# Thirteen row slots instead of fourteen, and a sixth w_q block kept on the chip

**Profile.** One profiled execution on the slowest core, in us unless ns is written; L12 is line 12 of the kernel. 1 busy time (PEld: TensorE's weight loads), 2 busy tenths in 40 slices (PEclk: granted clock), 3 DMA queues, 4 the chain that ended last, 5 costly groups with the idle time before them and its releaser, 6 DMA issues.

```text
span 1890.6 us, 19324 instructions
## 1 busy us (share of the span) xinstructions
PE 1560.9 (83%) x6495; PEld 850.4 (45%) x6495; DVE 1410.5 (75%) x3307; ACT 398.7 (21%) x988; POOL 1072.8 (57%) x1178
## 2 busy tenths in 40 slices
PE   7897878878885987958576888565789999999996
PEld 4583345624563334436323557233344444444442
DVE  1369777897979656987988659998996655666666
ACT  2430134103411013321021221244561000000000
POOL 0124555576663566764465535577777666566663
PEclk9999879997998997978777569799899999999999
DMA  7669989999999999999898979899999999999997
GB/s 297 250 238 396 410 302 409 410 396 367 409 410 361 368 410 383 409 393 371 309 398 304 345 286 403 303 381 409 392 383 409 409 410 409 411 409 409 409 409 300
DMA packets 202851, 703.53 MB, mean 372 GB/s; under 512 B 24672, under 2 KB 32544, under 8 KB 201728
## 3 DMA queue, kind: packets, MB, share of 16 engines
q0 software_dynamic: 168752, 621.23, 84.1%
q1 hardware_dynamic: 31600, 78.15, 11.0%
q10 hardware_dynamic: 2400, 2.92, 0.4%
HBM read 693.44 MB, written 8.77 MB: 371 GB/s over the span
## 4 chain that ended last, share of the span: by engine, by line
PE 49%; DVE 22%; DMA 16%; POOL 6%; issue 3%; ACT 3%; SPq 0%; DVEq 0%; ACTq 0%; POOLq 0%
PE F L1255 22%; DVE rows L2098 9%; PE F L1137 5%; DMA rows<-in_u,eidx 4%; POOL rows L812 4%; DMA rows<-in_v,pair_idx 4%; DMA arena<-in_w_q 3%; PE F L886 3%; PE acc L1210 3%; PE F L1099 3%; POOL rows L822 2%; PE F L1060 2%; DVE arena L2067 1%; DVE arena L1939 1%; DVE arena L1931 1%
## 5 line engine op out<-in xcount | busy, mean ns | idle before, releaser
L2098 DVE CUSTOM_DVE_ANT_0 rows<-rows,xps 128x1024 f32<-128x1024 f32 x640 | 755.6, 1216 | 142.4 <-DMA rows<-in_u,eidx 137.0
L812 POOL DMA_INDIRECT rows<-in_u,eidx x640 | 612.0, 956 | 413.2 <-DVE dots L2098 161.2
L1255 PE MATMUL F<-rows,arena 128*128 128x512 f32 x1024 | 440.4, 592 | 2.6 <-DMA rows<-in_v 2.5
L822 POOL DMA_INDIRECT rows<-in_v,pair_idx x256 | 251.4, 982 | 179.9 <-DVE dots L2098 67.8
L1255 PEld LDWEIGHTS F<-rows,arena 128*128 128x128 f32 x1024 | 194.2, 190 | 248.7 <-issue 235.6
L1210 PE MATMUL acc<-rows,spread_w 128*32 128x512 f32 x1024 | 225.6, 658 | 42.8 <-DMA rows<-in_v,pair_idx 42.7
L2081 DVE SCALAR_TENSOR_TENSOR acc<-rows,dots,acc 128x1024 f32<-128x1024 f32 x127 | 163.6, 1288 | 93.4 <-DMA rows<-in_v,eidx 87.4
L1137 PE MATMUL F<-arena 128*128 128x128 f32 x1104 | 141.8, 290 | 27.8 <-DMA arena<-in_w_q 27.7
L886 PE MATMUL F<-arena 128*128 128x512 f32 (+1 forms) x288 | 129.1, 579 | 38.1 <-ACT arena L1400 20.9
L829 POOL DMA_INDIRECT rows<-in_v,eidx x128 | 121.8, 951 | 68.2 <-PE F L1255 42.7
L1137 PEld LDWEIGHTS F<-arena 128*128 128x128 f32 x1104 | 135.5, 202 | 40.4 <-issue 19.5
(11 more groups left out here) (300 smaller groups left out, 1639.8 us busy)
## 6 DMA issues: line engine op xcount, KB each, us to landing
rows<-in_v POOLq DMA_DIRECT2D x128, 512.0 KB, 11.6
arena<-in_w_q SPq DMA_DIRECT2D x49, 512.0 KB, 8.6
arena<-in_w_in SPq DMA_DIRECT2D x40, 512.0 KB, 7.0
rows<-in_u,eidx POOLq DMA_INDIRECT x640, 10.1
rows<-in_w_in POOLq DMA_DIRECT2D x4, 2048.0 KB, 12.5
rows<-in_w_q POOLq DMA_DIRECT2D x11, 512.0 KB, 15.2
arena<-in_w_o SPq DMA_DIRECT2D x8, 512.0 KB, 7.2
rows<-in_v,pair_idx POOLq DMA_INDIRECT x256, 7.9
```

The lines of the kernel that those rows point to most:

```text
L812: nc.gpsimd.indirect_dma_start(row_slot[place % SLOTS], None, a["u"], bass.IndirectOffsetOnAxis(eidx[:, EIDX_OF[t], pick:pick + 1], 0)).th ...
L822: nc.gpsimd.indirect_dma_start(row_slot[place % SLOTS], None, a["v"], bass.IndirectOffsetOnAxis(pair_idx[:, t, item:item + 1], 0)).then_in ...
L1255: last = mm(F[2 * j + half][:, :], dense[j][:, n, :], row_slot[place % SLOTS][:, 512 * half:512 * half + 512], start=False, stop=(n == KEY ...
L2098: v.tensor_tensor_reduce(row_slot[place % SLOTS], row_slot[place % SLOTS], xps[:, :], 1.0, 0.0, ALU.mult, ALU.add, dots[:, t, pick:pick + ...
```

**Starting point.**

| what | value |
|---|---|
| median of 3 runs | 1900.16 us (1895.27 to 1901.28) |
| profiled execution | 1892.38 us, span 1890.6 us |
| busy: TensorE (PE), VectorE (DVE), GpSimd (POOL), ScalarE (ACT) | 83%, 75%, 57%, 21% of the span |
| moved by DMA | 703.53 MB, mean 372 GB/s |
| share of the software queue (row gathers, v blocks) | 621.23 MB |
| chain of waits, by engine | PE 49%, DVE 22%, DMA 16%, POOL 6% |
| chain of waits, lines with w_q | PE query (L1137) 5%, w_q transfers into the arena 3% |
| final pass over v (L1255) on the chain | 22% |

**Reference program.**

```python
D_MODEL = 1024; PEER_HEADS = 8; PEER_N_KEYS = 128; PEER_DK = 256; PEER_TOPK = 16

h = x + mixer_output(ret_o, gate, mla_lat, gn_w, w_uv, w_o)
h = h + peer_ffn(rms_norm(h, ln2_w), w_q, sub_keys, u_tab, v_tab)
y = rms_norm(h, lnf_w)

def one_block(xb):                      # inside peer_ffn
    q = (xb @ w_q).reshape(blk, PEER_HEADS, 2, PEER_DK // 2)        # w_q: 1024 x 2048
    s = jnp.einsum('thpd,hpnd->thpn', q, sub_keys)
    top_s, top_i = lax.top_k(s, PEER_TOPK)
    ...
    best_s, best_j = lax.top_k(cand, PEER_TOPK)
    expert = jnp.take_along_axis(cand_idx, best_j, axis=-1)         # 128 rows for each token
    g = jax.nn.softmax(best_s.astype(jnp.float32), axis=-1).astype(xb.dtype)
    u = jnp.take(u_tab, expert, axis=0)
    a = jax.nn.gelu(jnp.einsum('td,thkd->thk', xb, u), approximate=False) * g
    v = jnp.take(v_tab, expert, axis=0)
    return jnp.einsum('thk,thkd->td', a, v)
```

**Modification.** One row slot goes (SLOTS 14 to 13), and its room in the on-chip memory takes a sixth kept block of w_q (Q_KEPT 5 to 6). HELD, worked out from the two, goes from 11 to 10. The values of the first tile (v_all), which lay in the slot that is gone, move to a half of spread_w that is free at that time. The tables of rows between steps stay as they are.

```diff
-SLOTS = 14
-Q_KEPT = 5
+SLOTS = 13
+Q_KEPT = 6
 HELD = min(SLOTS, HP - Q_KEPT)
...
         kdec = (spread_w[:, 0, 0:512], wv(R + 4096, 512))
...
-        v_all = fr(13312, 512)
+        v_all = spread_w[:, 0, 512:1024]
```

**Forecast.** The prediction took the DMA engines to bound the kernel up to the final pass. It summed -5.1 us for fewer loads and +4 us for hiatuses to about -1 us, giving 1899 us, with a range of 1889 to 1912 us.

**After the run.** New time over old: 1.0041, so close to no change.

The changed kernel takes 1904.46 us in the median of 17 runs (1895.76 to 1915.30), the kernel before 1899.26 us (1892.03 to 1905.28, 17 runs). The ratio is 1.0041 with a 95% interval of 1.0024 to 1.0059: slower, by about 7.8 us. The profiled executions are 1892.38 us before and 1908.10 us after.

The account below looks back on a forecast made before the run.

Parts of the forecast that it names:

- The DMA engines bound the kernel up to the final pass: From first gathers to final pass, most stretches move 409 GB/s, short only where VectorE is full with top-k steps.
- Four loads of 512 KB less give back 5.1 us: Query steps of tiles 1 to 4: one w_q block less each, 1.28 us apiece, 5.1 us saved on the path.
- a slot less costs nothing: Where DMA is full: a gather lands in 10.1 us, about eight rows, so thirteen slots cover it at no cost.
- In each long hiatus of VectorE one row, 1.28 us, is lost: At turns between tiles, engines run dry one row sooner; three to five count on the path, 4 to 6 us lost.
- The strongest way to a slower end: At the turns: ten or more hiatuses count, 14 us lost against 5 won, about 1909 us; slower by over 0.3%: 0.28.

**Why the prediction was wrong.**

The main cause of the measured loss is the shorter ring of row slots. With nothing changed but the ring's depth, thirteen gathers ahead instead of fourteen, the kernel took 1909.11 us against 1897.73 us, a ratio of 1.0060 (1.0036 to 1.0085), while with the old ring and four w_q loads less (one block left out and another used twice) it took 1897.06 us, a ratio of 1.0004 (0.9984 to 1.0025). The whole change is slower by a ratio of 1.0041 (1.0024 to 1.0059), 7.8 us; the forecast was no change, 1899 us. Point by point:

- *The DMA engines bound the kernel up to the final pass, and fall short only where VectorE is full with the top-k steps.* Borne out for about half of the time: full stretches move 409 GB/s before and after, but only 26 of the 51 stretches of 25 us between 150 and 1425 us are full in the kernel before, and between 1050 and 1100 us it is TensorE, at a granted clock of 0.50, that is busy for 47.5 of 50 us while the DMA share is 0.83 and 0.78. The final pass kept its length (442.4 and 441.9 us), so the loss lies ahead of it.
- *Four loads of 512 KB less give back 5.1 us.* This term was mis-sized: it is at most 3.0 us by the interval of the runs with four loads less and the old ring. In that kernel's trace the query steps of tiles 1 to 4 (the matmuls with w_q) got 7.5 us shorter (177.9 for 185.4 us), but of that only 3.1 us were left at the end of the gates, which VectorE computes behind the query after its top-k steps (the selection of experts). That these steps take over the path is how the traces read; it was not tested by itself.
- *With the DMA full, a slot less costs nothing, since thirteen slots cover the landing time.* This step failed. With the ring one shorter at every place except the 13 ahead of the longest waits for a slot, the kernel still lost 8.2 us (1.0043, 1.0024 to 1.0061). In the traces the two engines' waits for rows went from 179.7 us before to 192.5 us with depth thirteen and 201.8 us with depth twelve. The account that fits, not tested by itself: the landing time of one gather, 10.1 us, says how much must be in flight to keep the rate; it does not say how much must have landed so that VectorE and TensorE, each of which takes its rows in bursts between other steps, find theirs ready. All gathers go through one ordered ring, so a slot that waits for TensorE holds up rows for VectorE too (gathers of u waited 68.9 us for TensorE's sums of v in the kernel after, 44.7 us before).
- *In each long hiatus of VectorE one row, 1.28 us, is lost; three to five of these count, 4 to 6 us.* The mechanism was right: at the long waits one gather that used to be issued ahead of the wait is issued behind it (the one at place 457 of the ring went out at 846.51 us before, and at 876.01 us after, behind a wait of 17.61 us). Thirteen places have such waits of over 6 us in one or the other trace at full depth; with a gather pushed behind these alone the kernel lost 6.3 us (1.0033, 1.0009 to 1.0056), 0.5 us each on average, not 1.28. So this term came out at about the size foreseen, in part by luck: the price was too high and the count too low. The part held to be free cost about as much again.
- *The strongest way to a slower end: ten or more hiatuses count, and the users wait longer at each turn, 14 us lost, 5 us won, 1909 us.* Of the two forecasts this was the better account of the loss: 11.4 us (6.8 to 16.1) with the depth alone, of which the waits at the turns are a part. The 5 us set against it did not show.

Two traces alone would have said too much of one place. In the profiled pair 13 of 15.7 us came up between the top-k of tile 0 and the mixer of tile 1, where TensorE waited as long for rows of v as before (9.1 and 9.0 us from 250 to 325 us) but had granted clocks of 0.66, 0.70 and 0.75 in the 25 us stretches from 250 us on, against 0.73, 0.80 and 1.00 before. The stretch is longer in every trace with the shorter ring in it (249.2 to 251.5 us in four, against 239.3 to 244.6 us in three at full depth), and yet with the shorter ring in that stretch alone the kernel lost 2.3 us in its timed runs (1.0012, 0.9993 to 1.0030), at most 5.7 us. The mean granted clock of the timed runs is 0.8941 before (26 runs), 0.8926 after (17 runs), 0.8918 with the depth alone (8 runs) and 0.8917 with the shorter ring in that stretch alone (12 runs): the last two lost 11.4 and 2.3 us at the same clock. Within the kernels, an execution with a clock higher by 0.001 is faster by 0.74 us (a line fitted to these runs and those of the two kernels timed beside them); by that estimate, a correlation and no test, the clock goes with 1.1 us of the 7.8 us and 1.7 us of the 11.4 us. How the loss outside the 13 long waits divides over the many shorter ones was not tried, and stays open.

**What to carry to other kernels.**

Do not size a ring of buffers by the landing time of one transfer alone: here thirteen slots covered a landing of 10 us, and the fourteenth was still worth 11.4 us (6.8 to 16.1). Look at how unevenly the users take their buffers, and time a slot less. What a fifteenth would give was not tried. When memory is traded between a ring and data that stay on the chip, price the bytes saved at the place where the path runs: 2.1 MB less bought at most 3.0 us, and no gain that shows. In an ordered ring shared by two engines, find the waits for a slot by ring place in the trace; each of the 13 gathers that moved from ahead of a long wait to behind it cost about half a microsecond here (0.1 to 0.8 us by the interval).

**What the runs showed of the hardware that was not expected.**

Two executions of the same instructions with the same waits differed by 5.3 us in one stretch of 240 us, from the first query of tile 0 to that of tile 1: 239.30 us at a mean granted TensorE clock of 0.90 in the kernel before and 244.60 us at 0.88 in the one with four loads less, which differs only behind that stretch, with TensorE busy for 201.15 and 207.69 us. The granted clock has the two levels 0.5 and 1.0 in the records (1.2 and 2.4 GHz), and 23 to 26 timed runs of the kernel before spread over 18 to 19 us (1886.17 to 1904.60 us and 1884.33 to 1903.43 us). The Trainium skill, "TensorE: Matmul & The Clock Gate", section "What's actually happening", says that the point at which TensorE's clock changes level varies, since it depends on where the first matmul falls in a watch of its activity that runs on its own. The traces agree that it varies, with 0.90 and 0.88 for the same work; the reason they do not show.

In the 25 us stretches of the kernels before and after, the DMA engines never moved more than 414 GB/s, at a share of 1.03 (before, 275 to 300 us). The Trainium skill, "DMA: Bandwidth & Descriptors", section "Measured (HBM→SBUF, 128 partitions, SWDGE, issued from GpSimd)", gives 425 GB/s for one core alone with a transfer of 16 MB; the traces here, with transfers of mostly 512 KB beside each other, stay 3% below that.
